# The attention's prefetch waits for the nine loads of the sample's mixers

### What is the reference?

```python
h = _rms(x, norm_w[layer]).astype(dt)
p = h @ w_in[layer]
...
y_a, k_rows, v_rows = _mixer_attn(a_q, a_k, a_v, a_g, kv)
y_b, conv_new, sd_new = _mixer_delta(b_qkv, b_g, b_beta, b_a, conv_prefix, s_delta, ...)
y_c, sh_new = _mixer_hgrn(c_q, c_f, c_i, c_g, lower_bounds[layer], s_hgrn, hgrn_norm_w[layer])
y_d, pool_new = _mixer_pool(d_x, d_g, pool_prefix, start_pos, pool_w[layer], pool_scale[layer])
y = jnp.concatenate([y_a, y_b, y_c, y_d], axis=-1) @ w_out[layer]
x = x + y
```

### What was edited?

SyncE waits until the semaphore of the nine loads has reached its full count (16 for each load) before it issues the attention's prefetch. The same transfers are issued, in the same order on the queue; the three small stores stay behind the prefetch.

```diff
             load(tables[:, :], consts[:, ccols["ident"]:ccols["ident"] + P + MASK_W + 8 * R])
             load(small[:, :], io["mixer_w"].broadcast_to([P, 2 * D + BW + 2 * H]))
+            sp.wait_ge(loads, n_loads * 16)
             ahead(sp)
```

### What does the profiler show before the change?

How to read it: one execution, slowest core, us unless ns; L and a number is a source line. 1 busy time by engine, 2 the same in 40 slices (tenths; PEclk the granted TensorE clock), 3 DMA queues, 4 the chain that set the end, 5 groups by cost and what they waited for, 6 DMA issues and landing times. The chain is left out here.

```text
span 1458.8 us, 45193 instructions; the slowest of 8 cores (1432.5 to 1458.8 us)
## 1 busy us (share of the span) xinstructions
PE 1241.5 (85%) x20313; PEld 1049.5 (72%) x20313; DVE 620.3 (43%) x1369; ACT 489.0 (34%) x1016; POOL 301.1 (21%) x299
## 2 busy tenths in 40 slices
PE   2789889999999999999999979985667547897497
PEld 2679878888988888888988947765555435677265
DVE  3654455445435435435433123108753344432353
ACT  3643434343333333333332133215210032332342
POOL 0243134303223213213211001005422010011200
PEclk9899999999999999999999989996655555755699
DMA  7501110110320220220211435200000284610131
GB/s 177 185 31 60 50 42 32 60 47 16 74 62 16 73 65 15 73 65 16 72 56 34 131 89 172 91 4 5 4 6 3 80 225 127 203 49 19 51 130 58
DMA packets 69246, 100.89 MB, mean 69 GB/s; under 512 B 11239, under 2 KB 49909, under 8 KB 68918
## 3 DMA queue, kind: packets, MB, share of 16 engines
q1 hardware_dynamic: 65568, 92.61, 21.8%
q0 software_dynamic: 2176, 5.03, 0.9%
q10 hardware_dynamic: 1310, 0.37, 0.1%
HBM read 83.58 MB, written 15.49 MB: 68 GB/s over the span
## 5 line engine op out<-in xcount | busy, mean ns | idle before, releaser
L1486 PE MATMUL p_pj<-p_w_high,p_x_high 128*128 128x264 f32 (+4 forms) x704 | 241.8, 344 | 1.4 <-DVE p_w_low L1882 1.4
L1486 PE MATMUL p_pj<-p_w_high,p_x_low 128*128 128x264 f32 (+4 forms) x704 | 221.2, 314 | 0.3 <-issue 0.3
L1486 PE MATMUL p_pj<-p_w_low,p_x_high 128*128 128x264 f32 (+4 forms) x704 | 221.3, 314 | 0.0
L1486 PE MATMUL p_pj<-p_x_high,p_w_high 128*128 128x256 f32 x512 | 153.7, 300 | 28.2 <-DVE p_w_low L1882 27.8
L1486 PE MATMUL p_pj<-p_x_high,p_w_low 128*128 128x256 f32 x512 | 145.4, 284 | 0.0
L1486 PE MATMUL p_pj<-p_x_low,p_w_high 128*128 128x256 f32 x512 | 145.2, 284 | 0.0
L1486 PEld LDWEIGHTS p_pj<-p_w_high,p_x_high 128*128 128x128 f32 (+1 forms) x704 | 132.0, 187 | 16.0 <-issue 1.2
L1486 PEld LDWEIGHTS p_pj<-p_w_high,p_x_low 128*128 128x128 f32 (+1 forms) x704 | 132.3, 188 | 10.1
L1486 PEld LDWEIGHTS p_pj<-p_w_low,p_x_high 128*128 128x128 f32 (+1 forms) x704 | 132.3, 188 | 7.9
L1486 PEld LDWEIGHTS p_pj<-p_x_high,p_w_high 128*128 128x128 f32 x512 | 98.0, 191 | 30.8 <-issue 28.0
L1486 PEld LDWEIGHTS p_pj<-p_x_low,p_w_high 128*128 128x128 f32 x512 | 98.4, 192 | 0.4
(11 more groups left out here) (580 smaller groups left out, 2553.9 us busy)
## 6 DMA issues: line engine op xcount, KB each, us to landing
p_x_raw<-in_x_fm SPq DMA_DIRECT2D x32, 512.0 KB, 5.3
p_x_rows<-in_x_rows SPq DMA_DIRECT2D x16, 1024.0 KB
work<-in_w_in SPq DMA_DIRECT2D x8, 1024.0 KB, 12.2
work<-in_w_in SPq DMA_DIRECT2D x12, 512.0 KB, 6.9
c_prev<-att_rows SPq DMA_DIRECT2D x24, 256.0 KB, 11.5
att_rows<-p_rows SPq DMA_DIRECT2D x20, 256.0 KB, 2.3
wo<-in_w_out SPq DMA_DIRECT2D x4, 1024.0 KB
c_own<-att_rows SPq DMA_DIRECT2D x8, 384.0 KB, 7.3
```

What stands on the lines that cost most here:

```text
L1486: last = mm(out, lhs[a], rhs[b], start=start and n == 0, stop=stop and n == 2)
```

### How fast was the old version?

| | |
|---|---|
| Time, median of 3 runs | 1468.81 us (1463.17 to 1534.15) |
| Profiled execution | 1460.55 us, span of its slowest core 1458.8 us |
| Spans of the eight cores | 1432.5 to 1458.8 us |
| PE busy | 1241.5 us (85%) |
| DVE busy | 620.3 us (43%) |
| ACT busy | 489.0 us (34%) |
| DMA, mean over the span | 69 GB/s |
| TensorE's granted clock, mean of this core | 0.869 |

### Faster or slower?

The edit hardly moved the run time (-0.44%).

| | before | with the wait |
|---|---|---|
| Median of 22 runs each | 1462.71 us | 1452.6 us |
| Ratio to before, 95% interval | | 0.9956 [0.9936, 0.9977] |
| Profiled execution, span of the slowest core | 1458.8 us | 1448.9 us |

The kernel became faster by 0.44%, which is 0.0044 x 1462.71 = 6.4 us (3.4 to 9.4). The ratio, here and in the experiments, is of the fast runs alone, since some executions of either kernel are several per cent longer, while the medians are of all runs; so it is not the quotient of the two medians, which lie 10.1 us apart here. The median of before over 22 runs lies 6 us under the median of the first three of them, 1468.81 us, from which the forecast started. What the text calls the gain "by the runs" is always the ratio, applied to the median of before.

A forecast was written before the change was run, and what follows sets the result against it. At the seam before the sample's mixers nothing but data was taken to bound the kernel, TensorE idling for the nine loads. The sum was 1468.8 less 4 to 5 us, predicted 1464.5 us, range 1456 to 1474.

The forecast's parts named there:

- the stage starts 3 to 6 us earlier: At the start of the sample's mixers: they begin near 1172 instead of 1177 us, and everything behind moves with them.
- the loads land 4 to 7 us after the last issue: Before the sample's mixers, on engines without prefetch: estimated from 3.6 us for 128 KB pieces, about 0.6 MB, many short pieces.
- the later prefetch costs nothing: Before the attention: prefetch ends near 1203 us, first transposes run near 1216, so the delay fits with 10 us left.
- The strongest way to the other side: At the mixers' start: loads slow by themselves, landing at 1177 anyway; late prefetch and stores collide with mixers, 1471 us.

### Why was the prediction right in direction and size, and where it missed?

**The main cause.** The sample's mixers start when nine loads have landed, and five of them, on ScalarE's queue, were slowed by the attention's prefetch on SyncE's queue, because both queues share the 16 DMA engines. Before, on core 6, 365 of the five loads' 990 packets were still outstanding at 1170 us, 4 us after the prefetch's first issue, and they took until 1177 us, while the prefetch's queue used 88% of the engines' time, 93% with the five loads; with the wait all 990 were through by 1170 us. The time from the first issue to TensorE's start fell from 12.03 to 6.72 us (median of eight cores), and the runs put the gain at 6.4 us (3.4 to 9.4) of 1462.71.

**Bytes of another queue beside the loads.** With no wait but all nine loads on the prefetch's own queue, ahead of it, the start took 7.57 us and the kernel 0.9967 [0.9932, 1.0003] of the time before. The prefetch had hardly moved by then on core 7 (about 0.14 MB, start 6.95 us); on core 6 about 0.5 MB had, and there the start took 9.50 us. With the wait behind the prefetch's first 1.2 MB the start took 10.87 us. So the harm comes with the prefetch's bytes that are in the engines beside loads of another queue: 1.2 MB brought back 4.3 us, and in the kernel before, where about 2.0 MB had moved by TensorE's start (core 6), the start was 5.5 us later than with the wait. What bulk does to loads of its own queue when it does move beside them is not shown. The Trainium skill, "DMA: Bandwidth & Descriptors", section "Queues, rings and completion order", says that each DMA engine takes turns between its queues, packet by packet, and takes the descriptors of one ring in their order, though a later one may finish its write before an earlier one. The trace agrees as far as it goes: before, both queues move packets from 1165 to 1170 us (398 and 625) and from 1170 to 1177 us (765 and 365), and with all loads ahead of the prefetch in its own queue the start took 7.57 us, against 6.72 and 6.58 us with the wait.

**The forecast that the stage starts 3 to 6 us earlier, 4 to 5 in the sum.** This held: 5.3 us in the profiles. Behind it the mixers' stage took 43.11 us (median of the cores) in both kernels, so the gain was passed on whole to the attention's start, as the forecast had it. From there to the end the cores of one profile differ by up to 26 us, so that it reached the end is shown by the runs alone.

**The forecast that the loads land 4 to 7 us after the last issue.** This term was set somewhat too high. On core 6 the loads released TensorE 3.8 us after the last issue (1166.76 to 1170.52), and the median of the eight cores is 4.0 us (3.2 to 4.9). The forecast had made an allowance for the short pieces and the broadcast on top of the 3.6 us that a 128 KB transfer took, and hardly any of it was used. So the gain in the profiles, 5.3 us, lies just above the 4 to 5 us of the forecast's sum. By the runs it was 6.4 us, 0.44% instead of 0.3%, but their interval of 3.4 to 9.4 us holds both.

**The forecast that the later prefetch costs nothing.** This was right, but the reason given for it was wrong. The forecast measured the slack from the prefetch's end, near 1203 us, to the attention's first matmul, near 1216 us, and named 10 us, where its own two figures give 13. The prefetch in fact ended between 1198 and 1200 us, and 1213.58 was the attention's start. With the prefetch begun another 16.1 us later (its start 22.8 instead of 6.7 us behind the first issue), the mixers' stage grew from 43.1 to 50.0 us, so about 9 us were free. But what ran out was the wait for stores at the stage's end: the state's stores stand behind the prefetch on SyncE's queue and GpSimd's store shares the engines (5.9 us to landing instead of 2.0), and from the issue of GpSimd's store to the attention 9.65 us passed instead of 3.69, all on core 6. TensorE was released by the barrier at the stage's end and not by prefetched rows.

**The absolute time.** The forecast said 1464.5 us with a range of 1456 to 1474, from a median of before of 1468.81. The changed kernel's median was 1452.6, under the low end of that range, against one of before of 1462.71. The step between the two medians of before, 6 us, is as large as the effect, and the forecast's base, a median of three runs of which one took 1534.15 us, was high; by the ratio, the forecast's own base would give 0.9956 x 1468.81 = 1462.3 us.

**The strongest way to the other side**, that the loads are slow by themselves and land as late as before, is refuted by the same 6.72 us: of the 12.03 us before, no more than that was their own.

**Open.** The runs of two of the kernels were about 4 to 5 us faster than their profiles explain: with the wait, measured again on the chip of the experiments, 10.1 us (6.0 to 14.1) against 5.5 us, and with the prefetch's first block let in ahead, 5.1 us (0.9 to 9.4) against 1.1 us. By the plain medians of the runs these two gained 7.9 and 1.9 us. Behind the attention's start the cores of one profile scatter by more than such amounts, so one profile of each cannot say where they lie, and they need not be an effect at all.

### What carries over to other kernels?

When a stage starts with small loads and a bulk prefetch for the next is issued on another queue at the same time, the small loads can land late although they were issued no later than it. Hold the bulk until they have landed, or put them ahead of it in its own queue: this brought TensorE's start from 12 us down to 6.7 and 7.6 us. Of the two, only the wait made the whole kernel faster beyond the noise (ratios 0.9956 and 0.9931; with one queue it was 0.9967, with an interval that reaches 1.0003). Then check what stands behind the bulk in its queue and what the stage's end waits for: here about 9 us more of delay were free, and what lay beyond was lost to the wait for stores at the stage's end.

### What was not expected of the hardware?

With all nine loads on one queue the cores differ by their number: the odd ones started after 6.85 to 6.95 us, the even ones after 8.19 to 9.50 us. In the kernels with two queues there is no such pattern (before, 10.10 us on core 4 and 10.23 us on core 7). In the kernel with one queue, core 6 moved only 31, 43 and 66 packets in the three microseconds from 1166 to 1169, and 683 in the next; on core 7 at the same distance from its first issue the queue moved 267, 408 and 384. The slow stretch began before the prefetch was issued at 1167.74, so this core's prefetch does not explain its start. What does was not tried.

The wait itself leaves the DMA engines nearly idle for about 3 us (shares of 0.30 and 0.19 from 1168 to 1172 us), and no cost of this is seen: the mixers' stage took 43.11 us as before.
